# Every second unit of the feed-forward input projection by seven half products instead of eight

### What is the reference?

```python
h2 = rmsnorm(x, norm_ffn[l])
gate, up = jnp.split(h2 @ w_ffn_in[l], 2, axis=-1)    # 1024 -> 2 x 2816
x = x + (jax.nn.silu(gate) * up) @ w_ffn_out[l]       # 2816 -> 1024
...
mod = jax.nn.silu(c) @ w_ada[l] + b_ada[l]            # second block: 1024 -> 3072, one row
```

### What was edited?

The units are taken in 11 pairs. The first of a pair is computed as before, with gate and up interleaved. The second is computed by a Strassen-like scheme: tokens are halved (256), the contraction is halved (4 tiles of 128) and gate and up are the two output halves. Seven products P1 to P7 of 256 columns and 4 contraction tiles (12 matmuls each, 84 in all) replace eight (48 matmuls of 512 columns). They need four sums of token parts (T1 to T4, once) and four sums of weight parts (S1 to S4, each such unit), all split in high and low parts, and five sums of results. P2 accumulates onto the bank of P1, P4 onto that of P7, P3 onto that of P5, each after VectorE has read the bank. All low parts of this stage are made on VectorE. The multiplication of a modulation column by silu(c) moves from VectorE to eight ScalarE operations, and only 11 columns remain in this stage; 13 go along with the output projection. The activations stay whole in one tile and are split in high and low parts during and after the last pair. The diff, cut to its core:

```diff
+P1, P6, P7, P5, P2, P4, P3 = range(7)
+S1, S3, S2, S4 = range(4)
+T1, T2, T3, T4 = range(4)
+S_OF = {P6: S2, P7: S3, P5: S1, P3: S4}
+T_OF = {P5: T1, P6: T2, P7: T3, P4: T4}
+MADE = {P2: 1, P4: 1, P1: 2, P3: 3, P6: 4, P7: 5, P5: 6}
+R1, R6, R7, R5 = 1, 2, 3, 0
+R_OF = {P1: R1, P2: R1, P6: R6, P7: R7, P4: R7, P5: R5, P3: R5}
+PAIRS = FT // 2
+N_ADA = 24
...
+            def token_sum_hi(n):
+                act.wait_ge(s_t, T0 + KT // 2 + 3 * (n + 1))
+                A(t_hi[:, :, n, :], t_full[:, :, n, :], ACT.Copy).then_inc(s_t_hi, 1)
...
+            def block_hi(i, m):
+                if m == P2:
+                    act.wait_ge(s_unit_in[1], fin_loaded(i))
+                if m in S_OF:
+                    act.wait_ge(s_w_sum, i * 4 + (W_SUM0 + S_OF[m] + 1))
+                if m < 4:
+                    act.wait_ge(s_prod, quarter_done(i, m))
+                elif later(i):
+                    act.wait_ge(s_prod, prod_done(i - 1, P4 if m == P2 else m))
+                else:
+                    act.wait_ge(s_acc_full, first_tile(U_FIN))
+                hi, _, full = w_views(m)
+                A(hi, full, ACT.Copy).then_inc(s_w_hi, 1)
+
+            def half_hi(i, n):
+                if n == 0:
+                    act.wait_ge(s_unit_in[0], fin_loaded(i))
+                act.wait_ge(s_prod, prod_done(i - 1, (P6, P5)[n]))
+                A(quad(whi, 2 * n, 2), quad(raw, 2 * n, 2), ACT.Copy).then_inc(s_q_hi, 1)
+
+            def p6_out(i):
+                act.wait_ge(s_prod, prod_done(i, P6))
+                A(fc6[:, :], acc[R6][:, 0:H], ACT.Copy).then_inc(s_acc_free[R6], 1)
+
+            def gate_out(i):
+                act.wait_ge(s_prod, prod_done(i, P2))
+                A(fgate[:, EARLY], acc[R1][:, 0:H], ACT.Copy).then_inc(s_acc_free[R1], 1)
...
+            def ada_mul(n, slot, k0=0, k1=KT):
+                if k0 == 0:
+                    act.wait_ge(s_ada_in[slot], (n - slot) * 8 + 16)
+                for k in range(k0, k1):
+                    A(ada[:, slot, k, :], ada[:, slot, k, :], ACT.Copy, scale=silu_c[:, k:k + 1]).then_inc(s_ada_mul, 1)
...
+            def a_hi(k):
...
+                A(ahi[k][:, :], fa[:, k, :], ACT.Copy).then_inc(s_f_hi, 1)
...
+            def plain_unit(i, slot):
+                block_hi(i, P2)
+                if later(i):
+                    gate_sigmoid(i * 2 - 1)
+                block_hi(i, P1)
+                ada_mul(i, slot, 0, 3)
+                block_hi(i, P3)
+                ada_mul(i, slot, 3, 6)
+                block_hi(i, P6)
+                ada_mul(i, slot, 6, 8)
+                block_hi(i, P7)
+
+            def seven_unit(i):
+                block_hi(i, P5)
+                gate_sigmoid(i * 2)
+                p6_out(i)
+                half_hi(i + 1, 0)
+                half_hi(i + 1, 1)
+                gate_out(i)
...
+            last = PAIRS - 1
+            plain_unit(last, 0)
+            block_hi(last, P5)
+            gate_sigmoid(2 * last)
+            a_hi(0)
+            p6_out(last)
+            for k in range(1, 5):
+                a_hi(k)
+            fout_hi(0)
+            a_hi(5)
+            a_hi(6)
+            gate_out(last)
+            for k in range(7, 10):
+                a_hi(k)
+            fout_hi(1)
+            a_hi(10)
+            gate_sigmoid(2 * last + 1)
+            for k in range(11, FT):
+                a_hi(k)
...
+            def token_sums(k):
+                first = h_half[0][:, k % 4, :]
+                t1, t2, t3, t4 = (t_full[:, m, k % 4, :] for m in range(4))
+                dve.wait_ge(s_h_full, H_FULL0 + k + 1)
+                if k < KT // 2:
+                    V.tensor_tensor(t1, first[:, LATE], first[:, EARLY], ALU.subtract).then_inc(s_t, 1)
+                    return
+                second, done = h_half[1][:, k % 4, :], T0 + KT // 2 + 3 * (k % 4)
+                V.tensor_tensor(t3, second[:, LATE], first[:, LATE], ALU.subtract).then_inc(s_t, 1)
+                dve.wait_ge(s_t, done + 1)
+                V.tensor_tensor(t2, t3, first[:, EARLY], ALU.add).then_inc(s_t, 1)
+                dve.wait_ge(s_t, done + 2)
+                V.tensor_tensor(t4, second[:, EARLY], t2, ALU.subtract).then_inc(s_t, 1)
+
+            def token_sum_lo(n):
+                dve.wait_ge(s_t_hi, T_HI0 + n + 1)
+                V.tensor_tensor(t_lo[:, :, n, :], t_full[:, :, n, :], t_hi[:, :, n, :].bitcast(f32), ALU.subtract)\
+                    .then_inc(s_t_lo, 1)
...
-                dve.wait_ge(s_ada_in[slot], (n - slot) * 8 + 16)
-                V.tensor_tensor(w, w, silu_c.rearrange("p (k o) -> p k o", o=1).to_broadcast([P, KT, P]), ALU.mult)\
-                    .then_inc(s_ada_step, 1)
-                dve.wait_ge(s_ada_step, n * 3 + 1)
+                dve.wait_ge(s_ada_mul, n * 8 + (ADA_MUL0 + 8))
                 V.tensor_tensor(w[:, 0:4, :], w[:, 0:4, :], w[:, 4:8, :], ALU.add).then_inc(s_ada_step, 1)
-                dve.wait_ge(s_ada_step, n * 3 + 2)
+                dve.wait_ge(s_ada_step, n * 2 + 1)
                 V.tensor_tensor(w[:, 0:2, :], w[:, 0:2, :], w[:, 2:4, :], ALU.add).then_inc(s_ada_step, 1)
-                dve.wait_ge(s_ada_step, n * 3 + 3)
+                dve.wait_ge(s_ada_step, n * 2 + 2)
                 V.tensor_tensor(w[:, 0, :], w[:, 0, :], w[:, 1, :], ALU.add).then_inc(s_ada_sum, 1)
...
+            def weight_sums(i):
+                a11, a21, a22, a12 = w_part(0, 0), w_part(1, 0), w_part(1, 1), w_part(0, 1)
+                s1, s3, s2, s4 = (by_k(fs[:, n, :]) for n in range(4))
+                dve.wait_ge(s_unit_in[1], fin_loaded(i))
+                if not later(i):
+                    dve.wait_ge(s_acc_full, first_tile(U_FIN))
+                V.tensor_tensor(s1, a21, a22, ALU.add).then_inc(s_w_sum, 1)
+                V.tensor_tensor(s3, a11, a21, ALU.subtract).then_inc(s_w_sum, 1)
+                dve.wait_ge(s_w_sum, i * 4 + (W_SUM0 + S1 + 1))
+                V.tensor_tensor(s2, s1, a11, ALU.subtract).then_inc(s_w_sum, 1)
+                dve.wait_ge(s_w_sum, i * 4 + (W_SUM0 + S2 + 1))
+                V.tensor_tensor(s4, a12, s2, ALU.subtract).then_inc(s_w_sum, 1)
+
+            def block_lo(i, m):
+                dve.wait_ge(s_w_hi, i * 6 + (W_HI0 + MADE[m]))
+                hi, lo, full = w_views(m)
+                V.tensor_tensor(lo, full, hi.bitcast(f32), ALU.subtract).then_inc(s_w_lo, 1)
+
+            def half_lo(i, n):
+                dve.wait_ge(s_q_hi, i * 2 + (Q_HI0 - 1 + n))
+                V.tensor_tensor(quad(wlo, 2 * n, 2), quad(raw, 2 * n, 2), quad(whi, 2 * n, 2).bitcast(f32),
+                                ALU.subtract).then_inc(s_q_lo, 1)
+
+            def comb_v(i):
+                dve.wait_ge(*handed_on(i, R6))
+                V.tensor_tensor(fv[:, :], fc6[:, :], acc[R1][:, 0:H], ALU.add).then_inc(s_comb, 1)
+
+            def comb_w(i):
+                dve.wait_ge(s_prod, prod_done(i, P7))
+                dve.wait_ge(s_comb, i * 4 + (COMB0 + 1))
+                V.tensor_tensor(fw[:, :], fv[:, :], acc[R7][:, 0:H], ALU.add).then_inc(s_comb, 1)
+
+            def comb_22(i):
+                dve.wait_ge(s_prod, prod_done(i, P5))
+                dve.wait_ge(s_comb, i * 4 + (COMB0 + 2))
+                V.tensor_tensor(fup[:, LATE], fw[:, :], acc[R5][:, 0:H], ALU.add).then_inc(s_comb, 1)
...
+                V.tensor_tensor(fup[:, EARLY], fv[:, :], acc[R7][:, 0:H], ALU.add).then_inc(s_acc_free[R7], 1)
...
+                V.tensor_tensor(fgate[:, LATE], fv[:, :], acc[R5][:, 0:H], ALU.add).then_inc(s_acc_free[R5], 1)
...
+            def plain_unit(i):
+                if later(i):
+                    comb_12(i - 1)
+                    seven_norm(i - 1)
+                weight_sums(i)
+                block_lo(i, P2)
+                if later(i):
+                    seven_times_up(i - 1)
+                for m in (P1, P3, P6, P7):
+                    block_lo(i, m)
+
+            def seven_unit(i, slot):
+                block_lo(i, P5)
+                seven_out(i - 1)
+                plain_norm(i)
+                plain_gate(i)
+                plain_out(i)
+                comb_v(i)
+                half_lo(i + 1, 0)
+                comb_w(i)
+                comb_22(i)
+                half_lo(i + 1, 1)
+                ada_sum(i, slot)
+                comb_21(i)
+
...
+            last = PAIRS - 1
+            plain_unit(last)
+            block_lo(last, P5)
+            seven_out(last - 1)
+            plain_norm(last)
+            plain_gate(last)
+            a_low(0)
+            plain_out(last)
+            comb_v(last)
+            a_low(1)
+            comb_w(last)
+            a_low(2)
+            comb_22(last)
+            n = FT // 2 * P
+            dve.wait_ge(s_unit_hi, U_FOUT + 1)
+            V.tensor_tensor(wlo[:, 0, 0:n], raw[:, 0, 0:n], whi[:, 0, 0:n].bitcast(f32), ALU.subtract)\
+                .then_inc(s_unit_lo, FT)
+            a_low(3)
+            a_low(4)
+            ada_sum(last, 0)
```

(244 more changed lines are left out.)

108 lines of the change are left out of this document (68 added, 40 removed).

### What did one profiled run look like?

One profiled execution on the slowest core, in us unless ns is written; L12 is line 12 of the kernel. 1 busy time (PEld: TensorE's weight loads), 2 busy tenths in 40 slices (PEclk: granted clock), 3 DMA queues, 4 the chain that ended last, 5 costly groups with the idle time before them and its releaser, 6 DMA issues.

```text
span 1321.5 us, 21094 instructions
## 1 busy us (share of the span) xinstructions
PE 1310.3 (99%) x8113; PEld 1088.2 (82%) x8113; DVE 747.5 (57%) x1421; ACT 570.7 (43%) x789; POOL 338.3 (26%) x95
## 2 busy tenths in 40 slices
PE   8999999999999999999999999999999999999997
PEld 6888989888888888888888888777788888888886
DVE  4763462864456766666744480222397778845336
ACT  5645253362253222222232252555665565654333
POOL 6421222234433000000144304422211112124441
PEclk9999999999999999999999999999999999999999
DMA  6332332314235555455433443332223222323321
GB/s 194 91 96 64 95 95 64 95 49 163 92 96 155 142 140 140 138 140 140 115 105 87 122 103 110 85 106 82 64 66 90 71 65 69 93 65 107 117 96 64
DMA packets 199637, 134.55 MB, mean 102 GB/s; under 512 B 5719, under 2 KB 190920, under 8 KB 199574
## 3 DMA queue, kind: packets, MB, share of 16 engines
q1 hardware_dynamic: 198342, 131.41, 34.1%
q10 hardware_dynamic: 848, 1.60, 0.4%
q0 software_dynamic: 384, 0.64, 0.2%
HBM read 131.51 MB, written 2.12 MB: 101 GB/s over the span
## 4 chain that ended last, share of the span: by engine, by line
PE 98%; DVE 1%; ACT 0%; DMA 0%; issue 0%; ACTq 0%; DVEq 0%
PE acc L495 22%; PE acc L496 22%; PE acc L497 22%; PE acc L504 3%; PE acc L506 3%; PE acc L505 3%; PE acc L519 1%; PE acc L520 1%; PE acc L518 1%; PE acc L2644 1%; PE acc L2642 1%; PE acc L2643 1%; PE acc L2497 1%; PE acc L2499 1%; PE acc L2498 1%; PE mid L2542 1%
## 5 line engine op out<-in xcount | busy, mean ns | idle before, releaser
L473 POOL TENSOR_TENSOR wlo<-raw,whi 128x2048 fp32r<-128x2048 f32 (+1 forms) x74 | 323.3, 4369 | 945.4 <-ACT whi L469 945.3
L495 PE MATMUL acc<-hhi,whi 128*128 128x512 f32 x896 | 353.7, 395 | 0.0
L496 PE MATMUL acc<-hlo,whi 128*128 128x512 f32 x896 | 349.3, 390 | 0.0
L497 PE MATMUL acc<-hhi,wlo 128*128 128x512 f32 x896 | 349.2, 390 | 0.0
L469 ACT ACTIVATE whi<-raw 128x2048 fp32r<-128x2048 f32 (+1 forms) x108 | 199.7, 1849 | 106.6 <-PE acc L497 90.3
L497 PEld LDWEIGHTS acc<-hhi,wlo 128*128 128x128 f32 x896 | 168.3, 188 | 35.4
L495 PEld LDWEIGHTS acc<-hhi,whi 128*128 128x128 f32 x896 | 168.4, 188 | 34.5 <-issue 0.9
L496 PEld LDWEIGHTS acc<-hlo,whi 128*128 128x128 f32 x896 | 168.5, 188 | 33.6 <-issue 0.2
L1281 DVE TENSOR_TENSOR wlo<-raw,whi 128x2048 fp32r<-128x2048 f32 (+1 forms) x34 | 76.5, 2251 | 21.9 <-ACT whi L469 21.9
L504 PE MATMUL acc<-hhi,whi 128*128 128x512 f32 x160 | 65.5, 409 | 0.0
L495 PE MATMUL acc<-ahi,whi 128*128 128x512 f32 x165 | 64.5, 391 | 0.0
(11 more groups left out here) (420 smaller groups left out, 2347.5 us busy)
## 6 DMA issues: line engine op xcount, KB each, us to landing
raw<-in_w_in_dram SPq DMA_DIRECT2D x56, 512.0 KB
raw<-in_w_in_dram SPq DMA_DIRECT2D x26, 1024.0 KB
raw<-in_w_ffn_in_dram SPq DMA_DIRECT2D x44, 512.0 KB
ada<-in_w_ada_dram SPq DMA_DIRECT2D x24, 512.0 KB, 3.8
raw<-in_w_ffn_out_dram SPq DMA_DIRECT2D x16, 704.0 KB
raw<-in_w_out_dram SPq DMA_DIRECT2D x8, 1024.0 KB
xnat<-in_x_dram SPq DMA_DIRECT2D x8, 512.0 KB, 5.9
raw<-in_w_branch_gla_dram SPq DMA_DIRECT2D x4, 1024.0 KB
```

Of the source, the lines that this page charges most:

```text
L473: nc.gpsimd.tensor_tensor(wlo[:, slot, 0:n], raw[:, slot, 0:n], whi[:, slot, 0:n].bitcast(f32), ALU.subtract).then_inc(s_unit_lo, 1)
L495: nc.tensor.matmul(acc[bank][:, :], h, xh[:, k, :], start=(k == 0), stop=False)
L496: nc.tensor.matmul(acc[bank][:, :], h, xl[:, k, :], start=False, stop=False)
L497: last = nc.tensor.matmul(acc[bank][:, :], lo, xh[:, k, :], start=False, stop=(k == nk - 1))
```

### What were the times without the change?

| what | before |
|---|---|
| time, median of three | 1324.07 us |
| the profiled execution's own time | 1323.29 us |
| its span | 1321.5 us |
| TensorE (PE) busy | 1310.3 us, 99% |
| VectorE (DVE) busy | 747.5 us, 57% |
| ScalarE (ACT) busy | 570.7 us, 43% |
| GpSimd (POOL) busy | 338.3 us, 26% |
| granted TensorE clock, mean | 0.999 |
| TensorE's share of the chain that ended last | 98% |

### What was expected?

The prediction took TensorE to bound the kernel, at 99% of the span. From 1324.1 us it took 8.2 for cheaper products and added 1.5 for VectorE stalls and 3.7 for the exit: 1321.1 us, range 1316.5 to 1328.

### Did it help?

Run time went up by 1.1%.

The changed kernel takes 1339.13 us, the median of four runs (1338.63 to 1339.69), against 1324.13 us for the kernel before, the median of four too: 15.0 us slower, a ratio of 1.0114 (95% interval 1.0102 to 1.0126). The profiled execution took 1339.26 us with a span of 1337.5 us; that of before had 1321.5 us.

A forecast was written before the change was run, and what follows sets the result against it.

The forecast's parts named there:

- The half products: Feed-forward projection on TensorE: 84 halves at 0.1207 us replace 48 wholes at 0.227 us, removing 0.74 us from each of 11 units, 8.2 us.
- The sum: Whole kernel: 1324.1 - 8.2 + 1.5 + 3.7 = 1321.1 us, from product gain, VectorE stalls and exit.
- 0.15 us of stall a pair: Middle pairs: VectorE's sum for the fifth product comes just when due, the sixth's behind a low part; 1.5 us in all.
- the case for "slower": Every pair: VectorE's chain to the sums misses by 0.8 us; with token sums late at entry, 1329 us; slower had chance 0.24.
- the estimate of 17.5: VectorE's work for each pair of units, from operation lengths: some 17.5 us of about 21.2 us, which fits.
- The exit: Last pair and second projection: VectorE reaches the eleventh low part about 3 us late, last seven-product unit stalls 0.6 us; 3.7 us.
- the count: Exit: twenty-two low parts of 0.69 us on VectorE, one taken every 0.68 us; the eleventh about 3 us late.
- neither term: The two terms giving time back: VectorE's stall in the pairs, 1.5 us, and the exit, 3.7 us.

### Why was the prediction wrong?

The prediction was 1321.1 us, 3 us faster; the measured time was 1339.1 us, 15 us slower. It held in the middle of the stage and failed at both ends, by about 14 us at the exit and about 9 at the entry.

- **The half products were priced rightly.** The sum had 84 half-width matmuls at 0.1207 us against 48 whole ones at 0.227 us, 0.74 us gained a pair. Measured, a pair fell from 22.25 to 21.23 us, 1.02 us, of which about 0.24 us is the modulation column that left the stage (11.125 us a unit less 48 x 0.2267). That is 0.8 us for the products.
- **VectorE kept pace in every middle pair.** The sum took 0.15 us of stall a pair, 1.5 us in all, and the case for "slower" was 0.8 us a pair. Neither came: between 460 and 620 us TensorE waits for nothing, and VectorE is busy 16.2 of the 21.23 us of a pair (453.5 to 474.7 us), less than the estimate of 17.5.
- **The exit was put at 3.7 us and cost about 14: this is the main cause.** The output projection took 129.0 us instead of 112.1. Of the 16.9 us, 2.6 are eleven more single-column matmuls that moved there (11 x 0.24; they left the stage before). Of the other 14.3, 13.5 can be read off. The first two tiles ran 4.1 us late. TensorE then stood 6.5 us for VectorE's fold of a modulation column (the sums over its parts), and after that it ran at half clock, fourteen starts in 6.1 us instead of 3.2. With eleven of the twenty-two low parts of the activations cut to 16 columns that wait was 0.4 us and the kernel 8.4 us faster, so the low parts at the end held VectorE. They did it in two ways: by their length, and by pushing VectorE's last operations into GpSimd's low parts (660.6 to 669.5 us), which stretched two of them by 4.2 us; no run took that stretching away alone. The failed step was where the count ended: it followed the low parts to the eleventh tile and took the delay there, about 3 us, for the whole exit. That delay was near the 4.1 us measured, in part by luck, since GpSimd stretched one of those low parts from 0.69 to 3.54 us and the forecast had no such term. VectorE also had the other eleven, the sums of the finished tiles and the moved column behind them, and TensorE asked for that column at the end of the second tile.
- **The entry was left out of the sum, and cost about 9 us.** The token sums came up only in the case for a slower result. The stage began 3.2 us late, 1.2 of which were there at 9 us and have nothing to do with the change. The first pair took 29.1 us instead of 21.2; the kernel before is 1.1 us over its steady pace in this stage too, so some 7 us are left. One cause is ScalarE's place in order: the first column's DMA was issued only at 412.75 us, when the token sums had freed its memory, and ScalarE stood 3.75 us for it with high parts for TensorE behind it. With that multiplication put after the pair the kernel was 4.2 us faster and the pair took 25.8 us. Another is GpSimd: with two of its low parts on VectorE instead the kernel was 4.2 us faster, partly at the exit. What is left of the first pair was not taken apart.
- **The half clock was in neither term.** After the waits at 402.9 and 670.9 us the granted clock was 0.5 for stretches of 3 and 6 us. By the starts, these two cost about 1.5 and 2.9 us in the changed kernel.
- **The ends are one account with few overlaps.** With the column taken one tile later, the first multiplication moved and the two low parts on VectorE, the kernel took 1327.05 us, 3.0 us over before; alone the edits gave 4.5, 4.2 and 4.2 us. Not shown: what a kernel would gain whose activations are split as they are made, as before. Their memory holds the weight parts and sums of the stage, so it wasn't tried.

### What carries over to other kernels?

Price a cheaper inner loop and its two ends as separate sums: here eleven passes gained 11.2 us (2.6 of it work that only moved), and the ends cost more than twice that. Work taken out of a loop and put behind it lands on one engine in one burst; follow that engine's queue until it is empty, and look at every wait of the critical engine within that time, however small the operation waited for. Order counts beside load: an operation that waits for a DMA, put ahead of work for the critical engine in the same queue, passes its wait on.

### What did the runs show of the hardware?

- A VectorE operation between SBUF tiles can stretch until a GpSimd one is over: 4.65 us instead of 0.69 us, beside a GpSimd operation of 4.57 us. One with PSUM as one of its two inputs did not: 0.62 us at 663.9 us, in the middle of GpSimd's low parts (660.6 to 669.5 us), while the two operations behind it, with two SBUF inputs, took 1.95 and 3.64 us. It works the other way too. VectorE's last low parts and the operation at 662.2 us, back to back, kept their usual length (0.68 us) beside the same GpSimd work, and those two low parts of GpSimd took 8.89 us together, while one alone took 3.2. The Trainium skill says so, in "SBUF — State Buffer", section "SBUF: two separate sides": the shared pair "is an exclusive lock, not a bandwidth split", against VectorE operations with two SBUF inputs. The traces agree, with 4.65 us on VectorE and 8.89 us on GpSimd.
- With a new weight load each, two half-width matmuls take 2 x 0.1207 = 0.241 us and one of whole width 0.227: halving the width costs 0.015 us a pair. The Trainium skill, "TensorE: Matmul & The Clock Gate", section "Wait — 56ns, not 53.3ns?", gives 215.7 ns for 512 columns back to back; this case's starts lie 11 ns above that.
- The clock after a wait is not the same from run to run. The same two waits of 1.9 and 0.8 us at the start of the output projection were followed by full clock in the changed kernel and by eight starts 0.43 us apart (647.8 to 651.2 us) in the run with the first column moved, seven in the run with short low parts. That blurs what removing a wait is worth by some 2 us, and may be why single edits gave more or less than their waits.
